# Order of work around chunk copies, divisions and transposed tiles in an eight-core transformer layer

**Profile.** The page is one execution under the profiler, slowest core; times in us unless marked ns, Lnnn a source line. Parts: engine busy times, 40 slices in busy tenths (PEclk is TensorE's granted clock), DMA queues, the critical chain, the costliest instruction groups (busy, mean ns, idle before and its releaser), DMA issues.

```text
span 2013.1 us, 32638 instructions; the slowest of 8 cores (2002.1 to 2013.1 us)
## 1 busy us (share of the span) xinstructions
PE 1757.1 (87%) x11644; PEld 946.9 (47%) x11846; DVE 943.4 (47%) x1699; ACT 774.3 (38%) x1336; POOL 70.8 (4%) x89
## 2 busy tenths in 40 slices
PE   3776788888888888888766999999999999999999
PEld 1333455555555555555433444444444444444444
DVE  2157666665667777777543323333332333333212
ACT  0134766666667777777661101011010101011010
POOL 3010100000000000000110000000000000000000
PEclk8698999999999999999987999999999999999999
DMA  9651523122233311111989120110303011120201
GB/s 194 203 147 49 133 98 108 65 102 94 76 77 90 85 67 67 67 46 37 162 153 212 26 105 22 63 63 15 104 8 115 11 74 53 42 84 1 84 1 63
DMA packets 70685, 164.30 MB, mean 82 GB/s; under 512 B 5504, under 2 KB 34816, under 8 KB 70528
## 3 DMA queue, kind: packets, MB, share of 16 engines
q1 hardware_dynamic: 50816, 134.60, 19.6%
q0 software_dynamic: 19712, 27.59, 9.1%
HBM read 156.21 MB, written 33.55 MB: 94 GB/s over the span
## 4 chain that ended last, share of the span: by engine, by line
PE 63%; ACT 11%; DVE 10%; issue 10%; DMA 4%; SPq 1%; DVEq 0%; ACTq 0%; POOLq 0%
PE p_pss L826 15%; PE p_pss L831 15%; PE p_po L843 15%; ACT t_P L1020 4%; PE p_fb L652 4%; PE p_fb L687 4%; PE p_po L782 2%; PE p_fb L621 2%; DMA t_stage<-w_mod 2%; DVE t_xnT L1055 2%; PE p_pss L762 2%; ACT t_raw L908 1%; PE p_pss L610 1%; DVE t_ms L1082 1%; DVE t_o_sb L1142 1%
## 5 line engine op out<-in xcount | busy, mean ns | idle before, releaser
L1020 ACT ACTIVATE t_P<-p_pss 128x1024 bf16<-128x1024 f32 x378 | 383.4, 1027 | 151.1 <-PE p_pss L762 88.9
L1034 ACT ACTIVATE t_sg<-p_pss 128x512 f32<-128x512 f32 x176 | 105.1, 597 | 777.0 <-PE p_pss L826 777.0
L652 PE MATMUL p_fb<-t_w_in_bf,t_xnT 128*128 128x512 bf16 (+1 forms) x1246 | 290.5, 365 | 81.5 <-ACT t_raw L908 50.2
L826 PE MATMUL p_pss<-t_xn2T,t_wg 128*128 128x512 bf16 x1376 | 330.8, 380 | 4.2 <-DVE t_xn2T L1223 2.5
L831 PE MATMUL p_pss<-t_xn2T,t_wu 128*128 128x512 bf16 x1380 | 330.0, 379 | 1.5
L1342 DVE TENSOR_TENSOR t_actT<-p_pss,t_sg 128x512 bf16<-128x512 f32 x176 | 121.8, 692 | 420.6 <-PE p_pss L831 415.0
L843 PE MATMUL p_po<-t_wd,t_actT 128*128 128x512 bf16 x1380 | 303.7, 379 | 1.5
L831 PEld LDWEIGHTS p_pss<-t_xn2T,t_wu 128*128 128x128 bf16 x1408 | 137.8, 98 | 166.2 <-issue 0.2
L843 PEld LDWEIGHTS p_po<-t_wd,t_actT 128*128 128x128 bf16 x1408 | 137.7, 98 | 166.1
L826 PEld LDWEIGHTS p_pss<-t_xn2T,t_wg 128*128 128x128 bf16 x1408 | 136.8, 98 | 163.0 <-issue 4.4
L652 PEld LDWEIGHTS p_fb<-t_w_in_bf,t_xnT 128*128 128x128 bf16 x1328 | 121.2, 99 | 187.4 <-issue 99.1
(11 more groups left out here) (111 smaller groups left out, 1653.1 us busy)
## 6 DMA issues: line engine op xcount, KB each, us to landing
t_stage<-w_mod SPq DMA_DIRECT2D x24, 1024.0 KB, 8.3
t_xt<-x SPq DMA_DIRECT2D x32, 512.0 KB, 4.6
t_xres<-x SPq DMA_DIRECT2D x32, 512.0 KB, 3.7
xs_scratch<-t_xres SPq DMA_DIRECT2D x32, 512.0 KB, 2.6
t_xin<-xs_scratch SPq DMA_DIRECT2D x32, 512.0 KB, 4.4
t_xrs<-xs_scratch SPq DMA_DIRECT2D x32, 512.0 KB, 3.6
out<-t_xrs SPq DMA_DIRECT2D x32, 512.0 KB, 2.6
t_ebias<-biasB POOLq DMA_DIRECT2D x21, 256.0 KB, 6.8
```

Of the source, the lines that this page charges most:

```text
L652: mm = e.matmul(bank[:, 0:width], xnT[(x // 2) % 2][:, k, (x % 2) * 128:(x % 2 + 1) * 128], w_in[:, k, c0:c0 + width], start=(k == 0), sto ...
L826: mm = e.matmul(pg[J % 2], wg[g][:, k, jj * 128:(jj + 1) * 128], xn2T[blk % 2][:, k, :], start=(k == 0), stop=(k == 7))
L1020: e.activation(P[:, G % RP, :], pss[G % 2][:], AF.Exp).then_inc(s_P, 1)
L1034: e.activation(sg[:], pg[J % 2], AF.Silu).then_inc(s_sg, 1)
```

**Timings so far.**

| | before |
|---|---|
| median of 3 runs | 2013.53 us (2012.48 to 2229.64) |
| profiled execution | 2015.16 us, span of its slowest core 2013.1 us |
| spans of the cores, granted clock | 2002.1 to 2013.1 us, 0.971 to 0.974 |
| 500 to 700 us (attention), busy | PE 171.36, DVE 134.02, ACT 140.00 of 200 us |
| 700 to 900 us (attention), busy | PE 168.82, DVE 146.48, ACT 152.99 of 200 us |
| 1060 to 2013 us (FFN), busy | PE 928.03, DVE 292.79, ACT 109.27 of 953 us |
| chunk 4 of one tile, eight matmuls (L652) | 1.89 us, from 673.96 us |

**Reference program.**

```python
def reference(x, c, ctx, c_ctx, w_mod, b_mod, ...):      # per batch element: x 4096x1024, ctx 256x1024
    sh1, sc1, g1, sh2, sc2, g2 = split(silu(c) @ w_mod + b_mod)      # and the same from c_ctx for the context
    h  = modulate(rms_norm(x, norm1_g), sh1, sc1)
    hc = modulate(rms_norm(ctx, norm1_g), csh1, csc1)
    q_a, k_a, v_a, q_b, k_b, v_b = split(h @ w_in)         # 512, 128, 128, 512, 512, 512 columns, heads of 64
    # the same for hc; RMS norm of every q and k head; axial rotary positions on q_a, k_a
    o_a = window_attention(q_a, k_a, v_a, context, sink)   # mixer A: 8 heads, 2 kv heads, |i-j| <= 128
    o_b = neighbourhood_attention(q_b, k_b, v_b, context, rpb)   # mixer B: 8 heads, 8 x 16 window on a 64-wide grid
    x = x + g1 * (concat(rms_norm(o_a, on_a), rms_norm(o_b, on_b)) @ w_out)
    h2 = modulate(rms_norm(x, norm2_g), sh2, sc2)
    return x + g2 * ((silu(h2 @ w_gate) * (h2 @ w_up)) @ w_down)     # hidden width 2816
```

**Patch.** It reorders work within the iteration.

- In `take_chunk` the copy of a PSUM chunk into `raw` comes first, and its square is then computed from `raw` in SBUF, behind a wait for the copy. A new semaphore `s_sq` counts the squares, and the two users of `sq` and of `raw` on VectorE wait for it.
- On ScalarE chunk 2 is taken ahead of `o_square_b` and `roots1`.
- On VectorE `merge_half(m, 1)` comes ahead of `x_norm`, `divide_a` moves from behind `take_mT` to the front of the piece with `take_keys`, and `residual(m, 0)` comes one piece earlier, ahead of the second `take_xnT`.
- On TensorE, in odd iterations, the second half of the `xn` transposes goes between the halves of the output projection. The turn of the banks follows.

```diff
@@ _bank_turns @@
         if it % 2 and it < NX - 1:
-            uses += [("xnT", (it + 1) // 2, 0), ("xnT", (it + 1) // 2, 1)]
+            uses += [("xnT", (it + 1) // 2, 0)]
         if it > NX + 1:
             uses += [("xn2T", it - NX - 2)]
         if 0 <= m < NT:
-            uses += [("out", m, 0), ("out", m, 1)]
+            uses += [("out", m, 0)]
+        if it % 2 and it < NX - 1:
+            uses += [("xnT", (it + 1) // 2, 1)]
+        if 0 <= m < NT:
+            uses += [("out", m, 1)]
@@ pe_program: between @@
                 if it % 2 and it < NX - 1:
-                    xn_transposes((it + 1) // 2)
+                    xn_transposes((it + 1) // 2, 0)
                     yield
...
                 if 0 <= m < NT:
                     yield from out_projection(m, 0)
+                if it % 2 and it < NX - 1:
+                    xn_transposes((it + 1) // 2, 1)
+                    yield
+                if 0 <= m < NT:
                     yield from out_projection(m, 1)
@@ act_program: take_chunk @@
                 if c == 0:
-                    e.activation(halves(sq[:, 0:512]), s4, AF.Square, scale=HD ** -0.5)
-                    e.copy(halves(raw[:, 0:512]), s4).then_inc(s_eC, 1)
+                    e.copy(raw[:, 0:512].rearrange("p (j g d) -> p g j d", j=4, g=2, d=HD),
+                           src[:, 0:512].rearrange("p (g j d) -> p g j d", j=4, g=2, d=HD)).then_inc(s_eC, 1)
                 elif c == 1:
-                    e.activation(sq[:, 512:640], src[:, 0:128], AF.Square, scale=HD ** -0.5)
                     e.copy(raw[:, 512:640], src[:, 0:128])
                     e.copy(v[:, 0:2, 0:64], v26(src[:, 128:256])).then_inc(s_eC, 1)
                 elif c == 4:
                     e.copy(v[:, 2:10, 0:64], v26(src[:, 0:512])).then_inc(s_eC, 1)
+                    return
                 else:
-                    c0 = 1152 if c == 2 else 640
-                    e.activation(sq[:, c0:c0 + 512], src[:, 0:512], AF.Square, scale=HD ** -0.5)
-                    e.copy(raw[:, c0:c0 + 512], src[:, 0:512]).then_inc(s_eC, 1)
+                    e.copy(raw[:, c0:c0 + w], src[:, 0:w]).then_inc(s_eC, 1)
+                act.wait_ge(s_eC, c_count(x, c))
+                e.activation(sq[:, c0:c0 + w], raw[:, c0:c0 + w], AF.Square, scale=HD ** -0.5).then_inc(s_sq, 1)
@@ act_program: between @@
+                if 2 <= x < NX:
+                    take_chunk(x, 2)
                 if 0 <= m < NT:
                     o_square_b(m)
                 roots1(it + 3, 0 if x + 2 < NX else 1, 2 if 0 <= m < NT else 1)
-                if 2 <= x < NX:
-                    take_chunk(x, 2)
@@ dve_program: rope_add, head_sums @@
                 dve.wait_ge(s_rope, x + 1)
+                dve.wait_ge(s_sq, sq_count(x, 1))
...
-                dve.wait_ge(s_eC, c_count(x, 3))
+                dve.wait_ge(s_sq, sq_count(x, 3))
@@ dve_program: between @@
+                if 0 <= m < NT:
+                    merge_half(m, 1)
                 if x + 2 < NX:
                     x_norm(x + 2)
-                if 0 <= m < NT:
-                    merge_half(m, 1)
                 yield
                 if x < NX:
                     rope(x)
                 yield
+                if 0 <= n < NT:
+                    divide_a(n)
                 if 0 <= xq < NX:
                     take_keys(xq)
...
                 if 0 <= m < NT:
                     take_mT(m)
-                if 0 <= n < NT:
-                    divide_a(n)
                 yield
...
                 yield
+                if 0 <= m < NT:
+                    residual(m, 0)
+                yield
                 if it % 2 and it < NX - 1:
                     take_xnT((it + 1) // 2, 1)
-                yield
-                if 0 <= m < NT:
-                    residual(m, 0)
```

More of the change, by code:

```diff
@@ L368, in build @@
         s_sil, s_esink, s_row, s_eC, s_P, s_eb = sem("s_sil"), sem("s_esink"), sem("s_row"), sem("s_eC"), sem("s_P"), sem("s_eb")
-        s_xsq, s_osqA, s_osqB, s_x2sq, s_sg = sem("s_xsq"), sem("s_osqA"), sem("s_osqB"), sem("s_x2sq"), sem("s_sg")
+        s_xsq, s_osqA, s_osqB, s_x2sq, s_sg, s_sq = sem("s_xsq"), sem("s_osqA"), sem("s_osqB"), sem("s_x2sq"), sem("s_sg"), sem("s_sq")
         s_ln1, s_rs1, s_ln2, s_rs2, s_ln3, s_rs3 = sem("s_ln1"), sem("s_rs1"), sem("s_ln2"), sem("s_rs2"), sem("s_ln3"), sem("s_rs3")
@@ L389, in c_count, with sq_count @@
             return 3 * x + {1: 1, 3: 2, 4: 3}[c] if x < 2 else 6 + 5 * (x - 2) + c + 1
+        def sq_count(x, c):
+            return 2 * x + {1: 1, 3: 2}[c] if x < 2 else 4 + 4 * (x - 2) + c + 1
         def slab_count(q):
@@ L631, in columns, with xn_transposes @@
                 mm.then_inc(s_col, 1)
[L633 to L643, removed]
+            def xn_transposes(p, h):
+                bank = bf(banks.take(pe, ("xnT", p, h), s_eT, 2 * p + h + 1))
+                pe.wait_ge(s_xn, 2 * p + 2)
+                pe.wait_ge(s_idb, 1)
+                for k in range(4):
+                    for i in range(2):
+                        tr = e.transpose(bank[:, k * 256 + i * 128:k * 256 + (i + 1) * 128],
+                                         xn_bf[:, i, (4 * h + k) * 128:(4 * h + k + 1) * 128], idb[:])
+                tr.then_inc(s_T, 1)
             def chunk(x, c):
@@ L700, in pieces @@
             def pieces(it):
-                return 16 + (it % 2 and it < NX - 1) + 2 * (8 <= it < 20) + (it == 16) + (it > NX + 1)
+                return 16 + 2 * (it % 2 and it < NX - 1) + 2 * (8 <= it < 20) + (it == 16) + (it > NX + 1)
             def idle(count):
@@ L791, in pe_program @@
             columns(rowb, po)
-            xn_transposes(0)
+            xn_transposes(0, 0)
+            xn_transposes(0, 1)
             for it in range(LAST):
@@ L893, in take_chunk @@
                     v = vcaug[:, x] if x < 2 else vaug[:, (x - 2) % RKV]
+                c0 = (0, 512, 1152, 640)[c] if c < 4 else 0
+                w = 128 if c == 1 else 512
                 if c == 0:
-                    halves = lambda ap: ap.rearrange("p (j g d) -> p g j d", j=4, g=2, d=HD)
-                    s4 = src[:, 0:512].rearrange("p (g j d) -> p g j d", j=4, g=2, d=HD)
-                    e.activation(halves(sq[:, 0:512]), s4, AF.Square, scale=HD ** -0.5)
-                    e.copy(halves(raw[:, 0:512]), s4).then_inc(s_eC, 1)
+                    e.copy(raw[:, 0:512].rearrange("p (j g d) -> p g j d", j=4, g=2, d=HD),
+                           src[:, 0:512].rearrange("p (g j d) -> p g j d", j=4, g=2, d=HD)).then_inc(s_eC, 1)
                 elif c == 1:
-                    e.activation(sq[:, 512:640], src[:, 0:128], AF.Square, scale=HD ** -0.5)
                     e.copy(raw[:, 512:640], src[:, 0:128])
```

**Estimate beforehand.** It took an iteration of about 24.5 us as a relay of TensorE, ScalarE and VectorE. +0.9, +0.3 and -0.6 gave +0.6 us an iteration, 19 us in all, halved: 2013.5 + 10 gives 2023 us, range 1980 to 2050.

**Outcome.** Faster: a run takes 0.68% less time than it did.

The changed kernel takes 2000.7 us (median of 4 runs) against 2013.78 us before in the same runs. The ratio is 0.9932, with a 95% interval of 0.9912 to 0.9951, so it is faster by 0.7%. The slowest profiled core of the changed kernel spans 1995.3 us, and that of the kernel before 2013.1 us.

What follows compares the result with a forecast made beforehand.

Steps and rivals of the forecast that it cites:

- The sum of +0.6 us an iteration: Attention stage: +0.9 us on ScalarE, +0.3 us for chunk 4 and -0.6 us for the transposed tile, 19 us in all.
- The second wait moves, +0.3 us.: TensorE's wait for mixer A's division becomes chunk 4 waiting for the keys' bank, delaying mixer B's values: +0.3 us an iteration.
- ScalarE pays 0.9 us an iteration.: On ScalarE, making the square depend on the copy costs 0.3 us more for each of three chunks: +0.9 us an iteration.
- The stretch of ScalarE: ScalarE's gapless work of about 10 us an iteration, between TensorE's output projection and VectorE's work; the first wait sits beside it.
- The third, -0.6 us.: TensorE's wait for the transposed tile, 6.8 us in ten iterations, counted as gained nearly in full: -0.6 us an iteration.
- Halving the sum: The attention stage's 19 us was halved to 10 us, as some earlier bank releases should pass through.
- The way to the other side: Attention stage: chunk-copy and division waits vanish by half; with the third 1.1 + 0.6 us gained, less 0.9: about 0.8 us an iteration.

**Why the prediction was wrong.**

**Direction and size.** The forecast was 2023 us, 10 us slower, with 1980 to 2050 us as the range. The kernel took 2000.7 us, 13 us faster (0.9932, 0.9912 to 0.9951): inside the range, on the other side of the kernel before.

**The step that failed: one iteration stood for all 32.** The sum of +0.6 us an iteration was read from iterations near 660 us, in which no late slab of `w_mod` is computed, and multiplied by 32. Only 12 iterations are of that kind. The 24.5 us taken for an iteration is also the shorter of two lengths: 24.57 and 27.13 us take turns there, and with a slab the mean is 30.5 us. Cut into stretches, as the mean of 8 cores, the change gave -13.9 us in the 12 iterations with a slab, +5.2 us in the 12 without, -8.2 us in the last 7, and nothing in the start or the FFN. The sign was right for the iterations that were looked at, but by luck. There the chunk part alone came to nothing (309.8 to 309.5 us) where +0.9 us an iteration was forecast, and the three parts alone add up to -1.0 us in 12 iterations. The +5.2 us come from what the parts do together, with the small swap of the merge and the norm, and the sum did not have that.

**The main cause of the measured outcome** is that in the other stretches TensorE idled less: 32.2 us for 50.3 us with slabs, and 45.1 us for 52.1 us in the last 7 iterations (means of the six cores of each run whose traces have all matmul records). There the wait for mixer A's division went (12.6 us in the 12 iterations with slabs, 14.4 us in the last 7, on the slowest core of the kernel before), and those for chunk copies fell, without new ones of the same size. With the division alone moved, the kernel took 1994.92 us (0.9890 of before); with the chunk part alone 2000.99 us (0.9924). The iterations with slabs fell from 365.8 us to 352.6 us and 354.6 us, by the division and the chunk part alone, and to 351.9 us by the whole change. The transposed tiles take part of it back there: alone they leave the idle time as it is (50.3 to 50.1 us) and make TensorE's busy time 5.5 us longer, at a granted clock of 0.975 for 0.989. In the last 7 iterations the gain is the division's (153.9 to 144.9 us alone). In an iteration with a slab VectorE stood idle for 2.42 us behind the slab's matmuls, and the division fits into that gap; chunk 4 uses the slab's bank there and does not wait for the keys.

**"The second wait moves, +0.3 us."** The claim was that the division ahead of the keys' copy makes chunk 4 wait for the keys' bank. For the iterations without slabs that holds to the size: with the division alone moved they took 313.8 us for 309.8 us, +0.33 us each, as 12.0 us of waits for the division became 15.0 us of waits for the keys' copy. In the others it is wrong, as above. What it also missed is that this loss grows with the rest of the change. In the whole change the division costs 11.4 us in these 12 iterations (315.0 us, against 303.6 us with it put back). Most of it is waiting: with the division put back TensorE waited 7.4 us for it and 2.5 us for the keys' copy, in the changed kernel 15.9 us for the keys' copy, and its idle time is 7.7 us longer. The other 3.5 us are longer busy time, as the clock falls more often (0.974 for 0.989). Even the cores that kept 0.99 took 310.4 us, no less than before. With only the keys' copy put ahead of the division, the stretch took 300.2 us and the kernel 1980.69 us. That swap shows that the order of these two is the cause of the loss.

**"ScalarE pays 0.9 us an iteration."** The hand-over is real: copy and square start 0.68 us apart, before 0.48 us, so 0.2 us a chunk rather than 0.3. But as a term of the sum it was wrong, at +0.9 us for a part that measured nothing in these iterations. Copy first alone, with chunk 2 in its old place, cost 0.43 us an iteration without slabs (315.0 against 309.8 us in 12) and gained 0.57 us with them (359.0 against 365.8). And the move of chunk 2 ahead of mixer B's square and the roots was left out of the sum: it gave another 5.5 and 4.4 us in the two stretches, and so cancelled the hand-over's cost. The stretch of ScalarE was taken for the bound of the iteration, and the chunk copy's wait (12.5 us in ten iterations) was therefore put at nothing. With slabs the earlier copies took 9.0 us of idle time from TensorE, in the 12 iterations without them none.

**"The third, -0.6 us."** Mis-sized, and wrong for the other kind. The transposed tiles alone gave -0.39 us an iteration without slabs (309.8 to 305.1 us in 12), and +0.42 us with them (365.8 to 370.9), where TensorE's idle time stayed and its clock fell, as said above. The kernel took 2018.14 us with this part alone, 1.0013 of before (1.0002 to 1.0024).

**Halving the sum**, for earlier bank releases that should pass through, was no reading of a row, and could not have repaired a sum made over the wrong iterations. The way to the other side that was priced at 1988 us let two waits vanish by half in every iteration; in fact they vanish in some stretches and turn into a new wait in others.

Left open: why the transposed tiles lower the clock with slabs, how much of the gain there is each part's when all stand together, and which of the moves in the chunk part and the small swap of the merge with the norm shifts the keys' wait next to the one for chunk 3. The merge swap was in no run by itself, and the keys' copy ahead of the moved division was not tried on the kernel before.

**What to carry to other kernels.**

Sort the iterations by what they contain before a cost is multiplied by their number: the same reordering gave -1.1 us where a slab left VectorE idle and +0.3 us where it did not. When work moves ahead in an in-order engine, look at what it now stands in front of, and which buffer that one frees; here the cheapest of the three orders tried was the bank's release first (the keys' copy), then the division, worth 20 us in the changed kernel against the other way round. Compare an engine's idle time as well as its waits by name: with the transposed tiles moved one wait grew and others fell, the idle time stayed, and what was lost was clock. Price a change of several parts as a whole: with slabs the three parts alone gave 19.3 us together, and the whole change 13.9 us.

The Trainium skill, page "Perfetto Trace Analysis", section "Optimizing Tensor Performance", advises that independent matmul groups rotate through PSUM banks, so that their copies out overlap the next group. No run here changes the number of banks. In the kernel before, with two banks in strict turn, chunk 3's waits for chunk 2's copy come to 24.4 us in the 12 iterations with slabs, up to 2.3 us each.

**What was not expected of the hardware.**

TensorE's granted clock fell to half inside the attention stage of the changed kernel, also in the 12 iterations without slabs, where the kernel before keeps 1.00 on all cores. One iteration in windows:

```profile
671.90:674.80 2.90, 1.43 (x19) 0.92 (x18) 2.66 (x5) 2.81 (x6) 0.00 (x0) 1.00 0.23 47
674.80:677.70 2.90, 1.07 (x13) 0.82 (x14) 2.46 (x9) 2.24 (x3) 0.00 (x0) 0.76 0.83 287
677.70:682.00 4.30, 4.30 (x13) 1.80 (x14) 1.76 (x3) 0.00 (x0) 0.72 (x1) 0.50 0.10 38
```

TensorE was busy for 2.50 of 5.80 us, waiting 1.44 and then 1.81 us. The clock fell inside the second wait, between 676.0 and 676.5 us, and the next 4.3 us of work ran at 0.50, which is 1.2 of 2.4 GHz. Chunk 4 took 3.57 instead of 1.89 us, and the iteration 29.11 us. Another iteration of the same kernel had a wait of 1.44 us and again 1.81 us, and kept its clock:

```profile
729.80:732.80 3.00, 1.05 (x13) 0.80 (x14) 2.56 (x9) 2.37 (x3) 0.00 (x0) 1.00 0.93 346
732.80:736.00 3.20, 3.20 (x29) 2.15 (x30) 1.79 (x3) 0.73 (x1) 1.07 (x1) 1.00 0.01 3
```

It took 27.01 us. So the same two waits cost 2.1 us more in one place than in another. The cores differ in how often it happens: the 12 iterations without slabs took from 310.4 to 320.1 us over the 8 cores of the changed kernel, where the kernel before had 309.5 to 310.2 us on all of them. From 600 to 915 us core 1 of the changed kernel (310.4 us) was granted 0.99 and core 2 (320.1 us) 0.95.

The Trainium skill, page "TensorE: Matmul & The Clock Gate", section "What's actually happening", says that a clock gate sets TensorE's rate by how busy it has recently been. The trace agrees as far as it goes: the fall comes in a stretch of short waits, none above 1.81 us, while the same pair of waits elsewhere brought no fall. So the order of work can cost twice here, once by the wait and once by the clock behind it.
